# Four reorderings in a two-block network kernel: a convolution ahead of a scan, rotary copies and values exchanged, the first two blocks of an output product paired, score banks released one instruction earlier

## The chip, the cores and the metric

The kernel runs on one core of one Trainium2 chip. The metric is the device time of one execution in microseconds (us). Before the change its median is 3113.05 us over 3 runs (3109.62 to 3114.88).

A core has five engines with their own instruction streams: PE (TensorE, matrix products into the PSUM banks), DVE (VectorE), ACT (ScalarE), POOL (GpSimd) and SP (SyncE, which issues transfers here). Each runs its instructions in the order in which they were written. They are joined only by semaphores: an instruction raises one, another engine waits until it stands at a constant.

## The reference

Two blocks in float32, one after the other, on 1024 tokens of width 1024 (and, in the first, 256 context tokens). Cut to what the change touches:

```
# first block, two such layers
h  = x * (1 + scale) + shift
rk, rv, nk, nv, rq, rg, nq, ng, ... = split(h @ w_in)        # 12 parts
qh = axial_rope(heads(rq)); kh = axial_rope(heads(rk)) / 8   # retention: 6 heads of 64
o  = bidirectional_retention(qh, kh, heads(rv), decays)      # chunks of 128 tokens
s  = concat(q·k in an 8x16 window + bias, q·context)         # neighbourhood attention, 6 heads
y  = softmax(s) @ v * silu(g)
x  = layer_norm(alpha * x + gate * (concat(conv, ret, na) @ w_out))

# second block
z = rms_norm(x) @ w_in
xc = causal_conv4(u_rx) ; r, i = sigmoid(heads(xc) @ w_gates + b)
a = exp(-8 r softplus(-lambda)) ; u = sqrt(1 - a*a) * i * xc
h_t = a_t h_{t-1} + u_t                                      # a scan over the tokens
y_rnn = (h * gelu(u_rg)) @ w_rg_out
merged = gate_pool * y_pool + gate_rnn * y_rnn
x = x + rms_norm(merged @ w_o) ; x = x + rms_norm(ffn(rms_norm(x))) ; ...
```

## The kernel before

**Products.** A float32 product is computed in three passes of a reduced-precision type: high part of the weights by high part of the values, high by low, low by high. The unit of work on PE is a slab: 128 output channels, 8 steps over the 1024 input channels, three passes in each, in columns of 512 (the `slab` function; its matmuls are L643). Before a slab, SP has loaded the raw weights (128x1024), and GpSimd splits them into `w_hi` (L543) and `w_lo` (L547). There are two such pairs of buffers, s = 0 and 1, used in turn, so that GpSimd splits the weights of slab n + 2 as soon as slab n has finished. ScalarE moves results out of PSUM (`evac`, L1386) and makes high parts; VectorE makes low parts. `first_pair` (L681) is a slab function for two slabs at once, whose steps it interleaves with a lag of three. PE, with nothing to do, can run filler products whose result nobody reads (`keep_busy`, L617).

**What sets the order.** There is no scheduler. Each engine's program is written out by hand, stage by stage, and a position in it is a promise that everything ahead of it on that engine comes first.

**Attention (layers 1 and 2).** A unit is 128 queries of two heads. PE writes the scores of unit i into four banks (L955, and L959 for context queries). VectorE takes, for each head, the row maximum with the bias added (L2272, two rows in the trace: the operation and the read of its accumulator), and then writes the maximum with its sign changed (L2274) for ScalarE's exponential. PE may overwrite the banks with the next unit's scores when `nm_ready` is raised, which the sign change does.

**RoPE stage (each layer).** Slabs c = 0 to 5 here hold, at even c, 128 value channels (`VT`), at odd c a gate. ScalarE copies the rotated partner of one of six QK chunks into PSUM (`partners(c)`, four copies L1502), VectorE finishes that chunk (`rope c`, L2170 to L2172), and ScalarE can copy the next when VectorE has done. In between PE turns the value chunks c = 0, 1, 2 (`turn_values`, L787, transposes of `VT`) and VectorE centres them (`centred_values`, L2159, L2160), both by way of the same banks. Slab 4 on PE, which writes to those banks, waits for `vt_used`: two centred chunks. The first values' turn stands in slab 3 and waits for ScalarE's move of `VT` after slab 2.

**Recurrence (second block).** Channel chunks c = 0 to 7. PE alternates slabs: 2c gives the input of the convolution, 2c + 1 the gate's input. For a chunk VectorE does `convolved(c)` (L2616 to L2619, straight from the slab's banks, so slab 2c + 2 waits for it), `gated_input(c)` (L2626 to L2628), `recurred(c)` (memset L2632, L2633, the scan L2634, the product with the gelu L2636) and `low(c)` (L2641). ScalarE does the four sigmoids (L1800 to L1804, from the gate products L1172 that PE slips into the slabs), the high part (L1791), exponential and tanh (L1809, L1810), root (L1815) and gelu (L1824), with table loads in between. Its order around the change: sigmoids(2), high part (1), exponential and tanh (2), root (2), sigmoids(3), gelu(3). Slab 9 waits for gelu(3), whose banks it takes over.

**Output product `merged @ w_o`.** For each half of the tokens eight slabs. The values arrive from VectorE one input channel chunk after another (`g_lo`, L2689), and slab 0 waits for each at its step. Eight filler products stand ahead of it. In the second half a few small products for the norms are slipped into the slabs at given (slab, step) points: `half_columns` (L1241) and `half_rows` (L1250).

Of the kernel before, what the change touches and what calls it, by code (L numbers as in the profile page):

```python
# [8 lines left out]
ALU = mybir.AluOpType  # L9
# [5 lines left out]
KD = D // P  # L15
# [21 lines left out]
MASKED = -1e30  # L37
# [16 lines left out]
G_WO = G_PMIX + 16  # L54
# [31 lines left out]
POST_TOTAL, IN_TOTAL, TERM, INPUT, FACTORS = 3, 4, 5, 6, 7  # L86
TOKENS = [slice(0, 512), slice(512, SEQ)] * 2
# [7 lines left out]
SPLITS = {}  # L95
# [89 lines left out]
def build_kernel(nc, xT, cT, modw, vecs, mats, ropes, rets, bias, s8, s4, s2, rgw, poolw, pooltab, pT, outT):  # L185
    V, A, T, G = nc.vector, nc.scalar, nc.tensor, nc.gpsimd
    with ExitStack() as ctx:
# [120 lines left out]
        def sem(name):  # L308
            sems[name] = ctx.enter_context(nc.semaphore(name))
            return sems[name]  # L310
# [25 lines left out]

        bias_in = [sem("bias_in0"), sem("bias_in1")]
        s_ready, nm_ready = sem("s_ready"), sem("nm_ready")
        p_ready, pt_ready, pt_dve, pt_act = sem("p_ready"), sem("pt_ready"), sem("pt_dve"), sem("pt_act")
# [272 lines left out]
        def _(pe):  # L612
# [67 lines left out]

            def first_pair(g, hi, lo, name, idle, lag=3, segs=(SEC, SEC), slot=2, dead=0, freed=None):  # L681

                def part(s, k):

                    o = s * slot * BANK
                    for wt, xx, n in ((w_hi, hi, 0), (w_hi, lo, 1), (w_lo, hi, 2)):
                        for t0, c0, size in segs[s]:
                            last = T.matmul(ps[:, o + c0:o + c0 + size], wt[s][:, k * P:(k + 1) * P],
                                            xx[:, k, t0:t0 + size], start=(k == 0 and n == 0),
                                            stop=(k == KD - 1 and n == 2))  # L690
                    if k == KD - 1:
                        last.then_inc(slab_done, 1)

                pe.wait_ge(evac_done, g if freed is None else freed)
                keep_busy(dead, idle)
                pe.wait_ge(split_done, g + 1)
                for x in range(KD + lag):
                    if x < KD:
                        pe.wait_ge(sp_lo, SPLITS[name] + x + 1)
                        part(0, x)  # L700
                    if x == lag:
                        pe.wait_ge(split_done, g + 2)
                    if x >= lag:
                        part(1, x - lag)

# [55 lines left out]
            for l in range(2):  # L761
# [175 lines left out]
                def scores(i):  # L937

                    j, t = units[i]
                    if i:  # L940
                        if i == 1:
                            keep_busy(7, 4)
                        pe.wait_ge(nm_ready, 2 * (ub + i))
                    heads = [slice(HD * a, HD * (a + 1)) for a in range(2)]
# [316 lines left out]
            half = [[(0, 0, 512)], [(512, 0, 512)]]  # L1261
            for n in range(KD):
                slab(G_WO + n, n % 2, g_hi, g_lo, KD, half[0], 1, SPLITS["merged"] if n == 0 else None,
                     idle=4 if n == 0 else 0)
            steps = {(0, 3): lambda: half_columns(0, post_sum, POST_TOTAL, post_cols),
                     (1, 0): lambda: half_rows(0, post_inv, 0, post_spread),
                     (6, 0): lambda: half_columns(0, in_sum, IN_TOTAL, in_cols),
                     (6, 6): lambda: half_rows(0, in_inv, 4, in_spread)}
            for n in range(KD):
# [33 lines left out]
            for n in range(KD):  # L1303
                slab(G_LAST + n, n % 2, r_hi, r_lo, KD, half[0], 2, SPLITS["hid2"] if n == 0 else None)
            steps = {(0, 3): lambda: half_columns(2, post_sum, POST_TOTAL, post_cols, sq_g[:, 0, TOKENS[2]]),
                     (1, 0): lambda: half_rows(2, post_inv, 0, post_spread),
                     (6, 0): lambda: half_columns(2, in_sum, IN_TOTAL, in_cols, fft[:, TOKENS[2]]),
                     (7, 0): lambda: half_rows(2, in_inv, 4, in_spread)}
            for n in range(KD):
# [69 lines left out]
        def _(act):  # L1379
# [57 lines left out]
            for l in range(2):  # L1437
# [71 lines left out]
                for c in range(3):  # L1509
                    evac(g0 + 6 + 2 * c, VT[:, c, :], T1, 3)  # L1510
                    if c < 2:
                        partners(3 * c)
                        partners(3 * c + 1)
                    evac_part(g0 + 7 + 2 * c, Y[:, 2 + c, :], ACT.Silu)
                    if c == 1:
                        partners(5)
                    if c == 0:
# [8 lines left out]
                        A.activation(gch[:], lgl[:, 12:18], ACT.Exp, scale=float(P)).then_inc(wtab, 1)  # L1526
                        partners(2)
                for p in range(PAIRS):
# [533 lines left out]
        def _(dve):  # L2062
# [71 lines left out]
            for l in range(2):  # L2134
# [29 lines left out]
                for c in range(6):  # L2164
                    if c in (3, 4):
                        centred_values(c - 3)
                    x = QK[:, c, CTX:]
# [82 lines left out]
                def maxima(i):  # L2250
# [8 lines left out]
                    for a in range(2):  # L2259
# [8 lines left out]
                        else:  # L2268
                            b = zeros(j, 1, a)
                        p, s = [x.rearrange("p (c r) -> p c r", r=ROWS) for x in (probabilities(i, a)[:, :size],  # L2270
                                                                                  ps[:, o:o + size])]
                        own.link(V.tensor_tensor_reduce(out=p, in0=s, in1=b, scale=1.0, scalar=MASKED, op0=ALU.add,  # L2272
                                                        op1=ALU.max, accum_out=m[:, a:a + 1]))
                        V.tensor_scalar(m[:, 2 + a:3 + a], m[:, a:a + 1], -1.0, None, ALU.mult).then_inc(nm_ready, 1)  # L2274
# [376 lines left out]
            for c in range(8):  # L2651
                gated_input(c)
                recurred(c)
                if c + 2 < 8:
                    convolved(c + 2)
                low(c)
# [414 lines left out]
```

## Time and profile before

| what | value |
|---|---|
| median of 3 runs | 3113.05 us (3109.62 to 3114.88) |
| the profiled execution | 3113.23 us, span of its trace 3111.4 us |
| granted PE clock, mean | 0.993 |
| PE busy | 2998.3 us, 96% of the span |
| VectorE, GpSimd, ScalarE busy | 1454.1, 1280.3, 827.4 us |
| attention: layer 1, layer 2 | about 452 to 588 us, 1220 to 1330 us |
| RoPE stages | about 150 to 215 us, 960 to 1005 us |
| recurrence, second scan | about 1623 to 1650 us |
| output product w_o, start | about 2091 us |

The profiled execution is 1.83 us longer than its span: what lies before the first and after the last recorded instruction. In the rows further down a number in square brackets is the time an engine stood idle just before an instruction, with the engine, tile and line that released it.

### The profile page before, as it was taken

Reading aid. Unit: us, or ns where it says so; the run is one execution under the profiler, and the core shown is the slowest. Engines: PE = TensorE matmul, PEld = TensorE weight load, DVE = VectorE, ACT = ScalarE, POOL = GpSimd, SP = SyncE. Lnnn points to the kernel's source line nnn. Section 1 sums busy time; section 2 is a strip of 40 time slices with the busy share of each in tenths; the row PEclk is TensorE's granted clock in tenths of the full one; section 3 lists DMA queues with packets and bytes.
Section 4 is the critical chain, followed back from the end, with each engine's and each line's share of the span. In section 5 each row is a group of like instructions: output and inputs, shape, how many; then the busy total and the mean of one; then the engine's idle time right before and its main releaser. Section 6 shows DMA issues by size and latency. Waiting matters only on the chain.

```text
span 3111.4 us, 41011 instructions
## 1 busy us (share of the span) xinstructions
PE 2998.3 (96%) x16710; PEld 2451.0 (79%) x16710; DVE 1454.1 (47%) x1845; ACT 827.4 (27%) x1142; POOL 1280.3 (41%) x637
## 2 busy tenths in 40 slices
PE   7999998999999999999989999999999999999999
PEld 5887876788877787777767888777888888888877
DVE  3154418428725422924777402453662144144457
ACT  2141215302234122511566411114310011001252
POOL 2232220026652333036663444456743333443663
PEclk9999999999999999999999999999999999999999
DMA  6210111333231011113321111114411111111422
GB/s 243 85 35 15 41 31 49 114 116 136 65 136 41 15 36 50 60 67 95 122 88 41 48 48 51 41 53 137 142 54 51 50 47 47 47 48 48 149 75 81
DMA packets 69299, 225.54 MB, mean 72 GB/s; under 512 B 8608, under 2 KB 10400, under 8 KB 69152
## 3 DMA queue, kind: packets, MB, share of 16 engines
q1 hardware_dynamic: 47712, 162.55, 16.5%
q10 hardware_dynamic: 21440, 60.87, 5.3%
q8 instruction: 112, 1.84, 0.2%
q14 instruction: 35, 0.29, 0.0%
HBM read 206.62 MB, written 16.78 MB: 72 GB/s over the span
## 4 chain that ended last, share of the span: by engine, by line
PE 67%; issue 12%; DVE 8%; POOL 6%; DMA 4%; ACT 2%; POOLq 0%; SPq 0%; ACTq 0%; DVEq 0%
PE ps L643 59%; DMA raw<-s 3%; DVE Sb L2272 3%; POOL w_hi L543 3%; POOL w_lo L547 3%; PE ps L955 2%; PE ps L869 1%; DMA sinT<-ropes 1%; PE ps L787 0%; PE ps L875 0%; DVE g_lo L2689 0%; PE ps L891 0%; PE ps L846 0%; DVE st L2274 0%; DVE ST L2217 0%
## 5 line engine op out<-in xcount | busy, mean ns | idle before, releaser
L543 POOL TENSOR_TENSOR w_hi<-raw,pool_zero 128x1024 fp32r<-128x1024 f32 (+2 forms) x298 | 533.4, 1792 | 1733.7 <-PE ps L643 1639.5
L547 POOL TENSOR_TENSOR w_lo<-raw,w_hi 128x1024 fp32r<-128x1024 f32 (+2 forms) x298 | 712.1, 2392 | 22.0
L643 PE MATMUL ps<-g_hi,w_hi 128*128 128x512 f32 x1696 | 569.0, 395 | 17.8 <-DVE xc L2619 5.7
L643 PE MATMUL ps<-g_lo,w_hi 128*128 128x512 f32 x1696 | 562.3, 391 | 0.0
L643 PE MATMUL ps<-g_hi,w_lo 128*128 128x512 f32 x1696 | 539.6, 390 | 1.8 <-POOL w_lo L547 1.8
L643 PE MATMUL ps<-h_hi,w_hi 128*128 128x512 f32 (+1 forms) x1496 | 418.2, 371 | 2.5 <-DVE Y L2303 1.4
L643 PE MATMUL ps<-h_lo,w_hi 128*128 128x512 f32 (+1 forms) x1496 | 407.8, 364 | 0.0
L643 PE MATMUL ps<-h_hi,w_lo 128*128 128x512 f32 (+1 forms) x1496 | 394.8, 364 | 2.3 <-POOL w_lo L547 2.3
L643 PEld LDWEIGHTS ps<-g_hi,w_hi 128*128 128x128 f32 x1696 | 318.7, 188 | 94.8 <-issue 8.5
L643 PEld LDWEIGHTS ps<-g_hi,w_lo 128*128 128x128 f32 x1696 | 319.1, 188 | 69.6 <-POOL w_lo L547 2.6
L643 PEld LDWEIGHTS ps<-g_lo,w_hi 128*128 128x128 f32 x1696 | 319.7, 188 | 66.7 <-issue 0.5
L643 PEld LDWEIGHTS ps<-h_hi,w_hi 128*128 128x128 f32 x1496 | 255.3, 188 | 58.1 <-issue 10.0
L643 PEld LDWEIGHTS ps<-h_hi,w_lo 128*128 128x128 f32 x1496 | 254.6, 188 | 50.3 <-POOL w_lo L547 3.5
L643 PEld LDWEIGHTS ps<-h_lo,w_hi 128*128 128x128 f32 x1496 | 254.7, 188 | 46.9
L643 PE MATMUL ps<-r_hi,w_hi 128*128 128x512 f32 x576 | 188.3, 390 | 1.1 <-DVE r_lo L2837 0.8
L643 PE MATMUL ps<-r_lo,w_hi 128*128 128x512 f32 x576 | 187.8, 389 | 0.0
L643 PE MATMUL ps<-r_hi,w_lo 128*128 128x512 f32 x576 | 180.0, 389 | 0.0
L643 PEld LDWEIGHTS ps<-r_hi,w_hi 128*128 128x128 f32 x576 | 108.1, 188 | 24.2 <-DVE r_lo L2837 1.3
L643 PEld LDWEIGHTS ps<-r_hi,w_lo 128*128 128x128 f32 x576 | 108.0, 188 | 22.6 <-POOL w_lo L547 0.2
L643 PEld LDWEIGHTS ps<-r_lo,w_hi 128*128 128x128 f32 x576 | 108.1, 188 | 22.3
L2758 DVE TENSOR_TENSOR ps<-ps,token_scale 128x1024 f32<-128x1024 f32 (+1 forms) x27 | 30.0, 1111 | 196.0 <-PE ps L643 196.0
L1951 ACT ACTIVATE ffc<-ffc,vec 128x1024 f32<-128x1024 f32 (+1 forms) x27 | 28.5, 1057 | 310.4 <-DVE ffc L2767 310.4
(393 smaller groups left out, 3353.5 us busy)
## 6 DMA issues: line engine op xcount, KB each, us to landing
raw<-s SPq DMA_DIRECT2D x263, 512.0 KB, 3.5
modring<-modw ACTq DMA_DIRECT2D x32, 512.0 KB, 4.5
modfirst<-modw SPq DMA_DIRECT2D x4, 1024.0 KB, 18.0
modfirst<-modw ACTq DMA_DIRECT2D x4, 1024.0 KB, 24.7
x_saved<-Y ACTq DMA_DIRECT2D x1, 4096.0 KB, 15.1
x_part<-x_saved ACTq DMA_DIRECT2D x2, 2048.0 KB, 9.2
x_saved<-Y ACTq DMA_DIRECT2D x2, 2048.0 KB, 8.7
B<-x_saved ACTq DMA_DIRECT2D x1, 4096.0 KB, 14.0
```

What stands on the lines that cost most here:

```text
L543: last = G.tensor_tensor(hi, weights, none, ALU.add)
L547: last = G.tensor_tensor(lo, weights, hi.bitcast(F32), ALU.subtract)
L643: last = T.matmul(ps[:, o + c0:o + c0 + size], wt[s][:, k * P:(k + 1) * P], xx[:, k, t0:t0 + size], start=(x == 0 and n == 0), stop=(x == ...
L869: T.matmul(ps[r, c:c + P], ST[r, d, STATE_AT[d](n), :], qw[i % 2][r, d, t * P:(t + 1) * P], start=(t == 0 and x == 0), stop=False, skip_gr ...
L955: last = T.matmul(ps[:, o:o + size], QK[r, 3 + j, q0:q0 + P], QK[r, j, k0:k0 + size], start=True, stop=True)
L1951: A.activation(ffc[:, cs], ffc[:, cs], ACT.Gelu_apprx_tanh, bias=bias).then_inc(ff_gelu, 1)
L2272: own.link(V.tensor_tensor_reduce(out=p, in0=s, in1=b, scale=1.0, scalar=MASKED, op0=ALU.add, op1=ALU.max, accum_out=m[:, a:a + 1]))
L2758: own.link(V.tensor_tensor(gate, gate, token_scale[:, cs], ALU.mult))
```

## The change

It has five parts.

1. **Score banks.** The row maxima raise a semaphore of their own, `s_read`, when they have read the banks; PE's next scores wait for that instead of for the sign change.
2. **Convolution ahead of the scan.** `convolved(3)`, which stood behind `recurred(1)` on VectorE, stands in front of it. The other chunks keep their order.
3. **Values ahead of partners.** On ScalarE `partners(2)` moves from the end of the table work of c = 0 to behind the move of `VT` for c = 1. On VectorE `centred_values(0)` moves from in front of rope 3 to in front of rope 2; `centred_values(1)` stays in front of rope 4. Both layers run this code.
4. **Output product.** The first two slabs of the first half go through `first_pair` with a new argument `ready=6`: steps 0 to 5 of slab 0, steps 0 to 5 of slab 1, then 6 and 7 of each. The filler products ahead of them go.
5. **Norm products.** Four of them move to a later (slab, step).

```diff
-            def first_pair(g, hi, lo, name, idle, lag=3, segs=(SEC, SEC), slot=2, dead=0, freed=None):
+            def first_pair(g, hi, lo, name, idle, lag=3, segs=(SEC, SEC), slot=2, dead=0, freed=None, ready=0):
...
-                for x in range(KD + lag):
-                    if x < KD:
+                if ready:
+
+                    steps = [(s, x) for r in (range(ready), range(ready, KD)) for s in range(2) for x in r]
+                else:
+                    steps = [(s, x - lag * s) for x in range(KD + lag) for s in range(2) if 0 <= x - lag * s < KD]
+                for s, x in steps:
+                    if s == 0:
                         pe.wait_ge(sp_lo, SPLITS[name] + x + 1)
-                        part(0, x)
-                    if x == lag:
+                    elif x == 0:
                         pe.wait_ge(split_done, g + 2)
-                    if x >= lag:
-                        part(1, x - lag)
+                    part(s, x)
...
-                        pe.wait_ge(nm_ready, 2 * (ub + i))
+                        pe.wait_ge(s_read, 2 * (ub + i))
...
-            for n in range(KD):
-                slab(G_WO + n, n % 2, g_hi, g_lo, KD, half[0], 1, SPLITS["merged"] if n == 0 else None,
-                     idle=4 if n == 0 else 0)
+            first_pair(G_WO, g_hi, g_lo, "merged", 0, segs=(half[0], half[0]), slot=1, ready=6)
+            for n in range(2, KD):
+                slab(G_WO + n, n % 2, g_hi, g_lo, KD, half[0], 1)
...
-                     (6, 0): lambda: half_columns(0, in_sum, IN_TOTAL, in_cols),
-                     (6, 6): lambda: half_rows(0, in_inv, 4, in_spread)}
+                     (6, 6): lambda: half_columns(0, in_sum, IN_TOTAL, in_cols),
+                     (7, 4): lambda: half_rows(0, in_inv, 4, in_spread)}
...
-                     (6, 0): lambda: half_columns(2, in_sum, IN_TOTAL, in_cols, fft[:, TOKENS[2]]),
-                     (7, 0): lambda: half_rows(2, in_inv, 4, in_spread)}
+                     (7, 0): lambda: half_columns(2, in_sum, IN_TOTAL, in_cols, fft[:, TOKENS[2]]),
+                     (7, 6): lambda: half_rows(2, in_inv, 4, in_spread)}
...
                     evac(g0 + 6 + 2 * c, VT[:, c, :], T1, 3)
-                    if c < 2:
-                        partners(3 * c)
-                        partners(3 * c + 1)
+                    for x in ((0, 1), (2, 3, 4), ())[c]:
+                        partners(x)
...
-                        partners(2)
...
                 for c in range(6):
-                    if c in (3, 4):
-                        centred_values(c - 3)
+                    if c in (2, 4):
+                        centred_values(c // 2 - 1)
...
-                        own.link(V.tensor_tensor_reduce(out=p, in0=s, in1=b, scale=1.0, scalar=MASKED, op0=ALU.add,
-                                                        op1=ALU.max, accum_out=m[:, a:a + 1]))
+                        V.tensor_tensor_reduce(out=p, in0=s, in1=b, scale=1.0, scalar=MASKED, op0=ALU.add,
+                                               op1=ALU.max, accum_out=m[:, a:a + 1]).then_inc(s_read, 1)
+                        dve.wait_ge(s_read, 2 * (ub + i) + a + 1)
...
                 gated_input(c)
+                if c == 1:
+                    convolved(3)
                 recurred(c)
-                if c + 2 < 8:
+                if c != 1 and c + 2 < 8:
                     convolved(c + 2)
```

In the recurrence, VectorE's program from the end of `gated_input(1)` to `low(1)`, first before, then after (`B_89` holds chunk-wide temporaries, `C_93` the gelu, `xc_102` the convolution's result, `ps` the banks):

```order
L2628 TENSOR_TENSOR B_89<-B_89,xc_102 128x1024
L2632 MEMSET B_89 128x1 [waits rnn_mult,dve_step]
L2633 TENSOR_TENSOR B_89<-B_89 128x1024 [waits dve_step]
L2634 SCALAR_TENSOR_TENSOR B_89<-B_89 128x1024 [waits dve_step]
L2636 TENSOR_TENSOR B_89<-B_89,C_93 128x1024 [waits gelu_done,dve_step]
L2616 TENSOR_SCALAR xc_102<-ps,vec 128x1024 [waits slab_done]
L2618 SCALAR_TENSOR_TENSOR xc_102<-ps,vec,xc_102 128x1023 [waits dve_step]
L2618 SCALAR_TENSOR_TENSOR xc_102<-ps,vec,xc_102 128x1022 [waits dve_step]
L2619 SCALAR_TENSOR_TENSOR xc_102<-ps,vec,xc_102 128x1021 [waits dve_step]
L2641 TENSOR_TENSOR r_lo<-B_89,r_hi 128x1024 [waits sp_hi]
```

```order
L2631 TENSOR_TENSOR B_89<-B_89,xc_102 128x1024
L2619 TENSOR_SCALAR xc_102<-ps,vec 128x1024 [waits slab_done,dve_step]
L2621 SCALAR_TENSOR_TENSOR xc_102<-ps,vec,xc_102 128x1023 [waits dve_step]
L2621 SCALAR_TENSOR_TENSOR xc_102<-ps,vec,xc_102 128x1022 [waits dve_step]
L2622 SCALAR_TENSOR_TENSOR xc_102<-ps,vec,xc_102 128x1021 [waits dve_step]
L2635 MEMSET B_89 128x1 [waits rnn_mult]
L2636 TENSOR_TENSOR B_89<-B_89 128x1024 [waits dve_step]
L2637 SCALAR_TENSOR_TENSOR B_89<-B_89 128x1024 [waits dve_step]
L2639 TENSOR_TENSOR B_89<-B_89,C_93 128x1024 [waits gelu_done,dve_step]
L2644 TENSOR_TENSOR r_lo<-B_89,r_hi 128x1024 [waits sp_hi]
```

The four instructions of the convolution, which read the banks, now stand ahead of the memset, the two products and the scan. The lines are three further down after the change.

In the RoPE stage, ScalarE's program from the end of the table work (`gch`) on, before and after (`ps<-QK` are partner copies, `VT<-ps` the move of the values):

```order
L1526 ACTIVATE gch<-lg 128x6 [waits act_step]
L1502 ACTIVATE ps<-QK 32x1024 [waits rope_done,evac_done]
L1502 ACTIVATE ps<-QK 32x1024 x3
L1386 ACTIVATE VT<-ps 128x1280 [waits slab_done]
L1502 ACTIVATE ps<-QK 32x1024 [waits rope_done,evac_done]
L1502 ACTIVATE ps<-QK 32x1024 x3
L1502 ACTIVATE ps<-QK 32x1024 [waits rope_done,evac_done]
L1502 ACTIVATE ps<-QK 32x1024 x3
```

```order
L1529 ACTIVATE gch<-lg 128x6 [waits act_step]
L1390 ACTIVATE VT<-ps 128x1280 [waits slab_done]
L1506 ACTIVATE ps<-QK 32x1024 [waits rope_done,evac_done]
L1506 ACTIVATE ps<-QK 32x1024 x3
L1506 ACTIVATE ps<-QK 32x1024 [waits rope_done,evac_done]
L1506 ACTIVATE ps<-QK 32x1024 x3
L1506 ACTIVATE ps<-QK 32x1024 [waits rope_done,evac_done]
L1506 ACTIVATE ps<-QK 32x1024 x3
```

One group of four copies, `partners(2)`, has changed places with the move of `VT`.

On VectorE in the same stage, from rope 2 (before) and from the first centring (after) to the second centring (`rope_tmp`, `QK`: rope; `value_sums`, `Vt`: centring):

```order
L2170 TENSOR_TENSOR rope_tmp<-ps,sinT 128x1024 [waits rope_done,rot_ready]
L2171 TENSOR_TENSOR QK<-QK,cosT 128x1024 [waits dve_step]
L2172 TENSOR_TENSOR QK<-QK,rope_tmp 128x1024 [waits dve_step]
L2159 TENSOR_REDUCE value_sums<-ps 128x20 [waits vt_ready]
L2160 SCALAR_TENSOR_TENSOR Vt<-value_sums,ps 128x10x128 [waits dve_step]
L2170 TENSOR_TENSOR rope_tmp<-ps,sinT 128x1024 [waits rope_done,rot_ready]
L2171 TENSOR_TENSOR QK<-QK,cosT 128x1024 [waits dve_step]
L2172 TENSOR_TENSOR QK<-QK,rope_tmp 128x1024 [waits dve_step]
L2159 TENSOR_REDUCE value_sums<-ps 128x20 [waits vt_ready]
L2160 SCALAR_TENSOR_TENSOR Vt<-value_sums,ps 128x10x128 [waits dve_step]
```

```order
L2161 TENSOR_REDUCE value_sums<-ps 128x20 [waits vt_ready]
L2162 SCALAR_TENSOR_TENSOR Vt<-value_sums,ps 128x10x128 [waits dve_step]
L2172 TENSOR_TENSOR rope_tmp<-ps,sinT 128x1024 [waits rope_done,rot_ready]
L2173 TENSOR_TENSOR QK<-QK,cosT 128x1024 [waits dve_step]
L2174 TENSOR_TENSOR QK<-QK,rope_tmp 128x1024 [waits dve_step]
L2172 TENSOR_TENSOR rope_tmp<-ps,sinT 128x1024 [waits rope_done,rot_ready]
L2173 TENSOR_TENSOR QK<-QK,cosT 128x1024 [waits dve_step]
L2174 TENSOR_TENSOR QK<-QK,rope_tmp 128x1024 [waits dve_step]
L2161 TENSOR_REDUCE value_sums<-ps 128x20 [waits vt_ready]
L2162 SCALAR_TENSOR_TENSOR Vt<-value_sums,ps 128x10x128 [waits dve_step]
```

The first centring is one rope earlier; the second is where it was, behind rope 3.

## Rows read from the trace of the kernel before

**Rows 1.** The page, part 1: busy time, share of the span and instructions.

```profile
PE 2998.3 (96%) x16710; PEld 2451.0 (79%) x16710; DVE 1454.1 (47%) x1845; ACT 827.4 (27%) x1142; POOL 1280.3 (41%) x637
```

**Rows 2.** Waits of PE, whole span: engine line <- releaser: total us, times, longest.

```profile
PE ps L955 <- DVE st L2274: 24.1, 44, 1.7
...
PE ps L1241 <- DVE fft L2711: 0.6, 1, 0.6
```

**Rows 3.** Timeline, VectorE, attention of layer 1: start, length, operation [wait before].

```profile
570.49 0.08 DVE L2272 DVE_READ_ACCUMULATOR2_ANT st<- 128x1 f32 x1
570.61 0.15 DVE L2274 TENSOR_SCALAR st<-st 128x1 f32<-128x1 f32 x1
...
572.22 1.27 DVE L2272 CUSTOM_DVE_ANT_1 Sb<-ps,biasA 128x640 f32<-128x640 f32 x1 [0.23 <-PE ps L955]
```

**Rows 4.** Waits of VectorE, whole span, the row maxima's.

```profile
DVE Sb L2272 <- PE ps L955: 29.2, 30, 10.7
```

**Rows 5.** Timeline, VectorE, recurrence: scan of chunk 0, scan and product of chunk 1.

```profile
1604.54 3.87 DVE L2634 TENSOR_TENSOR_SCAN B<-B,second_gate 128x1024 f32<-128x1024 f32 x1
...
1626.24 2.29 DVE L2634 TENSOR_TENSOR_SCAN B<-B 128x1024 f32<-128x1024 f32 x1
1628.56 1.22 DVE L2636 TENSOR_TENSOR B<-B,C 128x1024 f32<-128x1024 f32 x1
```

**Rows 6.** Timeline, GpSimd, recurrence: two pieces of weight splits.

```profile
1606.33 4.27 POOL L547 TENSOR_TENSOR w_lo<-raw,w_hi 128x1024 fp32r<-128x1024 f32 x1
...
1629.44 2.10 POOL L543 TENSOR_TENSOR w_hi<-raw,pool_zero 128x1024 fp32r<-128x1024 f32 x1 [6.87 <-PE ps L643]
```

**Rows 7.** Timeline, ScalarE, recurrence, from chunk 1's high part on.

```profile
1630.59 1.06 ACT L1791 ACTIVATE r_hi<-B 128x1024 fp32r<-128x1024 f32 x1
...
1634.02 1.13 ACT L1810 ACTIVATE B<-B,lru_c 128x1024 f32<-128x1024 f32 x1
...
1638.78 1.06 ACT L1815 ACTIVATE B<-B 128x1024 f32<-128x1024 f32 x1 [2.33 <-DVE B L2627]
...
1643.00 1.11 ACT L1800 ACTIVATE B<-ps,vec 64x1024 f32<-64x1024 f32 x1 [1.85 <-PE ps L1172]
...
1648.81 1.03 ACT L1824 ACTIVATE C<-ps 128x1024 f32<-128x1024 f32 x1
```

**Rows 8.** Timeline, PE, recurrence: the first product of slab 8.

```profile
1635.05 1.22 PE L643 MATMUL ps<-g_hi,w_hi 128*128 128x512 f32 x2 [5.69 <-DVE xc L2619]
```

**Rows 9.** Windows, recurrence: busy us by engine (instructions), granted clock, DMA.

```profile
1635.00:1637.00 2.00, 1.95 (x5) 1.56 (x6) 1.87 (x2) 1.43 (x2) 0.00 (x0) 0.50 0.83 258
1637.00:1639.00 2.00, 2.00 (x7) 1.60 (x6) 1.97 (x3) 0.22 (x1) 0.00 (x0) 0.62 0.01 4
```

**Rows 10.** Timeline, ScalarE, RoPE stage of layer 1: four copies of one chunk.

```profile
174.14 4.12 ACT L1502 ACTIVATE ps<-QK 32x1024 f32<-32x1024 f32 x4
```

**Rows 11.** Timeline, PE, layer 1: the first products of slab 4.

```profile
189.31 0.75 PE L643 MATMUL ps<-h_hi,w_hi 128*128 128x512 f32 x3
```

**Rows 12.** Timeline, PE, layer 2: turn of the first values, slab 4.

```profile
969.82 2.39 PE L787 MATMUL ps<-cm,VT 128*128 128x128 f32 x10 [4.47 <-ACT VT L1386]
...
983.56 0.74 PE L643 MATMUL ps<-h_hi,w_hi 128*128 128x512 f32 x3
```

**Rows 13.** Timeline, VectorE, RoPE stage of layer 2.

```profile
981.81 1.49 DVE L2160 SCALAR_TENSOR_TENSOR Vt<-value_sums,ps 128x1280 f32<-128x1280 f32 x1
...
985.88 3.38 DVE L2171 TENSOR_TENSOR QK<-QK,cosT 128x1024 f32<-128x1024 f32 x1
```

**Rows 14.** Timeline, PE, output product: slab 0's seventh step, slab 3's first.

```profile
2103.55 0.79 PE L643 MATMUL ps<-g_hi,w_hi 128*128 128x512 f32 x1 [5.53 <-DVE g_lo L2689]
...
2118.72 0.39 PE L643 MATMUL ps<-g_hi,w_hi 128*128 128x512 f32 x1
```

**Rows 15.** Timeline, GpSimd, output product: end of slab 1's and slab 2's splits.

```profile
2094.37 3.26 POOL L547 TENSOR_TENSOR w_lo<-raw,w_hi 128x1024 fp32r<-128x1024 f32 x1
...
2108.53 2.38 POOL L547 TENSOR_TENSOR w_lo<-raw,w_hi 128x1024 fp32r<-128x1024 f32 x1
```

More of the change, by code:

```diff
@@ L337, in build_kernel @@
         bias_in = [sem("bias_in0"), sem("bias_in1")]
+        s_read = sem("s_read")
         s_ready, nm_ready = sem("s_ready"), sem("nm_ready")
```

## The prediction

> **What bounds the kernel now.** I read the page's busy times first: PE is busy 96% of the span [rows 1], so the time is PE's work plus the holes in it. The next view is the list of PE's waits, and the reader is to look there for waits that the change touches. One is spread out, the scores behind the sign change of the maxima, 24.1 us in 44 places, and one is a crumb of 0.6 us in front of a norm product [rows 2]. Three are single holes, read from PE's timeline: 5.69 us in the recurrence [rows 8], 4.47 us in layer 2 [rows 12], 5.53 us at the output product [rows 14]. The last views are the timelines of VectorE, ScalarE and GpSimd round each hole, because a hole can be closed only as far as the next wait of PE allows.
>
> **Score banks.** The bank can be given back when the second accumulator read ends, at 570.49 + 0.08 = 570.57, and not when the sign change ends, at 570.61 + 0.15 = 570.76 [rows 3]. So PE's scores may start 0.19 us earlier. That helps where VectorE then stands waiting for PE's scores, as it does for 0.23 us ahead of the next maximum, at 572.22 [rows 3]. Such waits occur 30 times [rows 4]. I leave out the first one of each layer, a long wait for the stage to begin. 28 x 0.19 = 5.3 us are gained. Where the unit has a bias to prepare, VectorE doesn't wait, and nothing is gained. At the least it is 0 (PE's own work or ScalarE's exponential takes over), at the most 28 x 0.23 = 6.4 and a short clock drop, some 8. I take 5.3.
>
> **Convolution ahead of the scan.** The scan of chunk 1 began at 1626.24 with a product of 1.22 and a memset in front, so the convolution now begins at about 1624.9. It took from the end of chunk 1's product, 1628.56 + 1.22 = 1629.78 [rows 5], to PE's release at 1635.05 [rows 8], 5.2 us. It now ends at 1630.1, and slab 8 starts 4.9 us earlier. The granted clock after the hole was 0.50 in the first two microseconds and 0.62 in the next two [rows 9], that is the low level of 1.2 GHz part of the time. The loss is 0.50 x 2 + 0.38 x 2 = 1.8 us, and it goes too. Slab 8 lasted from 1635.05 to 1649.84; without the 1.8 it takes 13.0 and ends at 1643.1.
>
> But slab 9 cannot follow. It waits for the gelu of chunk 3, which ended at 1648.81 + 1.03 = 1649.84 [rows 7], just in time. That gelu stands at the end of a ScalarE chain that starts with the high part of the product of chunk 1, and this product is now behind the convolution. Four instructions of VectorE moved back: a memset, a product (1.22), the scan (2.29), a product (1.22) [rows 5].
>
> They also come to lie beside GpSimd's split of weights, which starts at 1629.44 with an instruction of 2.10 [rows 6]; before, only the convolution lay there, which reads PSUM. What such company costs is seen in chunk 0: there the scan took 3.87 instead of 2.29 [rows 5], and the split beside it 4.27 [rows 6] against 2.38 for one alone [rows 15]. Either engine's instruction is longer by about the time the other one is still running. I therefore let them alternate: first piece of the split to 1631.5, product to 1632.7, second piece to 1635.0, scan to 1637.2, product to 1638.4. That is 8.6 us later than before.
>
> On ScalarE the high part starts there (it had been 0.8 late at 1630.59, because of the sigmoids), and to the end of the tanh it is 1634.02 + 1.13 - 1630.59 = 4.6 us [rows 7]: 1643.0. Two VectorE instructions follow (1.2 each), with a piece of slab 10's split between them, since slab 8 has just ended: 3.1 + 1.2, to 1647.3. From the root's start to the gelu's end it was 1649.84 - 1638.78 = 11.1, of which 1.85 was waiting for PE [rows 7], so 9.2 now: 1656.6. Slab 9 starts 6.8 us later than before, after 13 us without work, and pays the clock's 1.8 again. Term: +8.5. Ends: without any blocking by GpSimd the product ends 5.2 later, at 1635.0, the root can start at 1642.1, the gelu ends at 1651.3, +1.5 without the clock; if GpSimd wins each start, two more pieces of split, +11. Nothing later gives it back, since PE has no hole in the rest of the stage.
>
> The Trainium skill, page "SBUF — State Buffer", section "SBUF: two separate sides", says that VectorE and GpSimd share a pair of ports as an exclusive lock: whichever starts first, if the VectorE instruction has two inputs in SBUF, keeps the pair for its whole length, and the other blocks. The trace agrees, with 3.87 for 2.29. By that rule the term is the +8.5 above; by a mere sharing of bandwidth it would lie nearer to +3.
>
> **Values ahead of partners, layer 1.** PE did not wait here before. Now `partners(2)` follows the move of VT, which ended at 174.14 [rows 10], and each round of four copies (4.12) and a rope (three instructions of 1.2, with gaps 3.8 to 4.0) takes 8.1. Two rounds end at 190.2. The second centring follows at 2 x 1.5 = 3.0, to 193.2. Slab 4, which started at 189.31 [rows 11], needs it: +3.9, and a part of a clock drop, taken as 1.0, estimated from the 1.8 after a longer hole. Term: +4.9, ends 2.5 and 6.
>
> **The same, layer 2.** The move of VT no longer stands behind four copies, 4.12 us. PE's turn starts at 965.7 and not at 969.82 [rows 12], and its slab loses no clock behind the hole (about 1.3 of the 13.7 us to slab 4 at 983.56): PE would be at slab 4 at 978.2. But there it needs the second centring. Copies to 969.8, rope 2 to 973.6, copies to 977.9, rope 3 alone to 981.6, centring to 984.6: later than the 983.30 at which it ended, 981.81 + 1.49 [rows 13]. Slab 3's end also starts a split at 978.3, now beside rope 3, where 985.88 shows such an instruction at 3.38 instead of 1.22 [rows 13]. With two of them rope 3 ends at 985.1, and the centring at 988.1. Slab 4 starts at 988.1 instead of 983.56, +4.5, and 1.8 for the clock. Term: +6.3, ends 0 and 8. The hole of 4.47 is not closed but moved 12 us on and doubled.
>
> **Output product.** Before, slab 0 had done six steps when it waited until 2103.55 for the seventh value [rows 14]. Now six steps of slab 1 stand there, 18 matmuls at 0.23, 4.1 us, possible from 2094.37 + 3.26 = 2097.63, when slab 1's split is done [rows 15]: they end at 2101.8, inside the hole. The remaining steps of both end at about 2106.8. Late next is slab 2's split, which can start only when slab 0 ends, 2105.5. Before it was done at 2108.53 + 2.38 = 2110.9 [rows 15]; now, at 2.0 and 2.4, at 2109.9. Slab 2 starts its last passes there, and slab 3 begins at 2114.6, not 2118.72 [rows 14]: -4.1. Ends: -1, if the clock falls in the two short holes left, and -6. The filler products cost nothing where they stood, since the hole behind them was longer, and nothing by going.
>
> **Norm products.** Two had no wait; one waited 0.6 [rows 2], which goes: -0.6, ends 0 and -1.
>
> **Sum.** 8.5 + 4.9 + 6.3 - 4.1 - 0.6 - 5.3 = +9.7 us on the profiled execution of 3113.23 us, which stands 0.2 above the median: 3122.9, in round numbers 3123.
>
> **Rivals.**
>
> 1. The waits only move, and the engines do not block each other: recurrence +1.5, layer 1 +3.9, layer 2 +1.2, the rest -10.0. Sum -3.4, 3110. For it: centring and convolution read PSUM, and only a few instructions meet a split. Against it: the long instructions beside splits in chunk 0.
>
> 2. The holes close, and nothing is late next: faster. The place is slab 9. It decides from the point at which the gelu of chunk 3 ends before slab 8 does, at 1643.1. Then the recurrence gives 4.9 + 1.8 = 6.7 us, layer 2 5.4 (to 978.2), layer 1 nothing, and with 10.0 from the rest it is -22, 3091. For it: each part does remove the wait it names. Against it: ScalarE's order is fixed, and the gelu ended within 0.1 us of PE's need.
>
> 3. GpSimd wins each start, so that VectorE waits for two pieces of a split where I let it wait for one. Recurrence +11, layer 1 +6, layer 2 +8, with -10.0: +15, 3128. The lock of the Trainium skill's page "SBUF — State Buffer" (the same section) goes to whichever starts first and so allows this order as well.
>
> 4. The score banks give nothing, since another loop of the unit (products or exponential) is as long: 5.3 more than the forecast, 3128. For it: PE's list has other waits in that stage; against it, VectorE stands idle 28 times for PE alone.
>
> **How the numbers follow.** Forecast 0.58, rival 1 0.20, rival 2 0.07, rivals 3 and 4 together 0.15. A measurement of this kernel can tell 0.2%, 6.2 us, from no change: the band is 3106.8 to 3119.3. Rival 1 lies inside it, and so does the low end of the forecast (both clock drops and part of the blocking absent), 0.05: same 0.25. Rival 2 gives faster 0.07. The rest is slower, 0.68. The range reaches from rival 1 at 3110 to rivals 3 and 4 at 3129. The forecast's own range is 3116 to 3128.
>
> **What would show it.** In the profile after: PE's wait for the convolution is gone, and a wait of 8 to 14 us for the gelu stands at slab 9, at about 1643 to 1656; the scan of chunk 1 is over 3 us long or starts late; PE waits at slab 4 for the centred values in both layers, about 4 and 10 us, while the wait for VT in layer 2 is gone; slab 2 of the output product waits for its split some 3 us; the scores' waits fall by about 5 us in sum. The prediction is wrong if slab 9 starts before 1649.8, or if slab 4 of layer 2 starts before 983.6 counted from the same points.

## The result, and the profile after

The changed kernel takes 3126.26 us (median of 5 runs, 3123.29 to 3129.18) against 3113.05 us. The ratio is 1.0042, 95% interval [1.0032, 1.0053]: slower by 13 us, between 10 and 16.5. The forecast was 3123 in a range of 3110 to 3129. The profiled execution took 3123.29 us, the fastest of the five, with a span of 3121.5 us.

Busy times first (the page, part 1). They answer to [rows 1] and are as they were, so the time is in PE's holes:

```profile
PE 2994.5 (96%) x16702; PEld 2446.6 (78%) x16702; DVE 1458.2 (47%) x1845; ACT 827.2 (27%) x1142; POOL 1281.6 (41%) x637
```

PE's waits of the whole span in the changed kernel (engine, line <- releaser: total us, times, longest), which answer to [rows 2]:

```profile
PE ps L959 <- DVE st L2274: 18.9, 22, 1.5
...
PE ps L644 <- ACT C L1826: 14.2, 2, 12.5
PE ps L644 <- DVE Vt L2162: 13.0, 2, 9.3
...
PE ps L689 <- DVE g_lo L2694: 1.7, 2, 1.5
```

One entry is new, the second centred values (L2162), and one has grown, the gelu (L1826), whose longest wait of 12.5 is chunk 3's. The waits for the scores' banks fell from 44 to 22, and from 24.1 us to 18.9, and the one in front of a norm product is gone from the list.

To place the loss I set the start of each of GpSimd's 632 arithmetic instructions against the same one before, both counted from the start of their span. Both kernels have them in the same order, nearly all are weight splits, and a split is released by the end of a slab, so their offsets are PE's progress. Worked out from both traces, in us:

| stage | offset at its start | at its end | gathered there | forecast |
|---|---|---|---|---|
| start of the kernel, to 75 us | 0 | -1.8 | -1.8 | no change there |
| RoPE stage, layer 1 | -1.8 | +3.7 | +5.5 | +4.9 |
| attention, layer 1 | +3.7 | +0.2 | -3.5 | with layer 2: -5.3 |
| to the next stage | +0.2 | +1.2 | +1.0 | no change there |
| RoPE stage, layer 2 | +1.2 | +7.8 | +6.6 | +6.3 |
| attention, layer 2 | +7.8 | +6.0 | -1.8 | (above) |
| to the recurrence | +6.0 | +4.3 | -1.7 | no change there |
| recurrence | +4.3 | +13.2 | +9.0 | +8.5 |
| output product | +13.2 | +11.0 | -2.2 | -4.1 |
| to the last split | +11.0 | +10.1 | -0.9 | -0.6 |

The edited rows sum to +12.7, the rows without an edit to -2.5, and both together, rounding apart, to the 10.1 by which the two spans differ. The rows without an edit show what one profile is worth, and part of it is the granted clock. The -1.7 ahead of the recurrence is gathered at one place (1430 us in the kernel before), behind a wait of 3.5 us for `g_lo` that stands in both kernels: behind it the clock is at 0.50 for some 3 us in the kernel before, and at 1.00 in the changed one. In attention of layer 1 the kernel before has such a stretch at 543 us and the changed kernel has none. The kernel with the pair alone (below), whose attention is unedited, has none there either and gathers -1.6, so about half of the -3.5 need not be the edit's.

**Recurrence.** PE after, timeline (start, length, [wait before]); it answers to [rows 8]:

```profile
1634.43 0.72 PE L644 MATMUL ps<-g_hi,w_hi 128*128 128x512 f32 x2 [0.82 <-DVE xc L2622]
...
1660.31 1.22 PE L644 MATMUL ps<-g_hi,w_hi 128*128 128x512 f32 x2 [12.55 <-ACT C L1826]
```

Slab 8 waits 0.82 us and not 5.69, and slab 9 waits 12.55. VectorE's product, scan and product of chunk 1, and the product with the tanh of chunk 2 (answering to [rows 5]):

```profile
1634.43 2.23 DVE L2636 TENSOR_TENSOR B<-B 128x1024 f32<-128x1024 f32 x1
1636.70 4.37 DVE L2637 TENSOR_TENSOR_SCAN B<-B 128x1024 f32<-128x1024 f32 x1
1641.10 1.22 DVE L2639 TENSOR_TENSOR B<-B,C 128x1024 f32<-128x1024 f32 x1
...
1648.22 2.80 DVE L2630 SCALAR_TENSOR_TENSOR B<-B 128x1024 f32<-128x1024 f32 x1
```

GpSimd's split beside them ([rows 6]):

```profile
1633.69 1.90 POOL L544 TENSOR_TENSOR w_hi<-raw,pool_zero 128x1024 fp32r<-128x1024 f32 x1 [6.87 <-PE ps L644]
1635.66 3.26 POOL L548 TENSOR_TENSOR w_lo<-raw,w_hi 128x1024 fp32r<-128x1024 f32 x1
```

The product takes 2.23 us and the scan 4.37, where they took 1.22 and 2.29 alone. The first ends at 1636.66, 1.07 after the split's first piece; the scan ends at 1641.07, 2.15 after its second. So the two engines do alternate. ScalarE's chain from there ([rows 7]):

```profile
1642.36 1.06 ACT L1793 ACTIVATE r_hi<-B 128x1024 fp32r<-128x1024 f32 x1 [7.54 <-DVE B L2639]
...
1651.05 1.06 ACT L1817 ACTIVATE B<-B 128x1024 f32<-128x1024 f32 x1 [2.82 <-DVE B L2630]
...
1659.23 1.02 ACT L1826 ACTIVATE C<-ps 128x1024 f32<-128x1024 f32 x1
```

The high part waits 7.54 us for the product, the root 2.82, and the gelu ends at 1660.25, on which slab 9 starts. The granted clock then (windows: busy us by engine, granted clock, DMA; answering to [rows 9]):

```profile
1660.00:1662.00 2.00, 1.70 (x4) 1.41 (x5) 1.93 (x3) 1.96 (x3) 0.00 (x0) 0.50 0.00 0
1664.00:1666.00 2.00, 2.00 (x6) 1.54 (x5) 1.87 (x3) 1.98 (x2) 0.00 (x0) 0.50 0.00 0
1666.00:1667.00 1.00, 1.00 (x5) 0.83 (x4) 0.97 (x1) 0.13 (x1) 0.00 (x0) 0.84 0.00 0
```

It is 0.50, the level of 1.2 GHz, for nearly 6 us behind a wait of 12.55, where it was about 3.5 behind a wait of 5.69.

**RoPE stages.** PE in both layers ([rows 11, 12]):

```profile
191.39 1.14 PE L644 MATMUL ps<-h_hi,w_hi 128*128 128x512 f32 x3 [3.67 <-DVE Vt L2162]
...
967.27 1.31 PE L791 MATMUL ps<-cm,VT 128*128 128x128 f32 x10 [0.72 <-ACT VT L1390]
...
989.06 1.43 PE L644 MATMUL ps<-h_hi,w_hi 128*128 128x512 f32 x3 [9.32 <-DVE Vt L2162]
```

In layer 2 the turn of the first values waits 0.72 us and not 4.47, and slab 4 then 9.32. In layer 1 slab 4, which had no wait, waits 3.67. VectorE in layer 2, rope 3 and the second centring ([rows 13]):

```profile
980.78 2.02 DVE L2173 TENSOR_TENSOR QK<-QK,cosT 128x1024 f32<-128x1024 f32 x1
982.83 3.25 DVE L2174 TENSOR_TENSOR QK<-QK,rope_tmp 128x1024 f32<-128x1024 f32 x1
...
987.51 1.49 DVE L2162 SCALAR_TENSOR_TENSOR Vt<-value_sums,ps 128x1280 f32<-128x1280 f32 x1
```

Rope 3's last two instructions take 2.02 and 3.25 beside a split; the centring ends at 989.00, and PE goes on at 989.06.

**Output product.** PE ([rows 14]); 2110.91 is slab 1's first step, 2116.79 slab 0's seventh, 2121.08 and 2123.44 slab 2, 2129.71 slab 3's first:

```profile
2110.91 0.50 PE L689 MATMUL ps<-g_hi,w_hi 128*128 128x512 f32 x1 [0.84 <-POOL w_lo L548]
...
2116.79 0.50 PE L689 MATMUL ps<-g_hi,w_hi 128*128 128x512 f32 x1 [1.49 <-DVE g_lo L2694]
...
2121.08 0.47 PE L644 MATMUL ps<-g_hi,w_hi 128*128 128x512 f32 x1 [0.73 <-POOL w_hi L544]
...
2123.44 1.02 PE L644 MATMUL ps<-g_hi,w_lo 128*128 128x512 f32 x2 [1.19 <-POOL w_lo L548]
...
2129.71 0.39 PE L644 MATMUL ps<-g_hi,w_hi 128*128 128x512 f32 x1
```

The hole of 5.53 us is now five short ones, and the clock falls at the last of them:

```profile
2123.00:2127.00 4.00, 3.56 (x9) 2.78 (x10) 0.00 (x0) 0.00 (x0) 3.92 (x3) 0.59 1.01 415
```

### The profile page after: what moved, and what is told of

It is laid out like the page before. It is cut to its first block, busy times and chain, and to the rows that moved or that the text cites. A ratio compares the mean times of both kernels' runs of the same rounds, so it can differ in the third digit from the quotient of the medians.

```text
span 3121.5 us, 40994 instructions
## 1 busy us (share of the span) xinstructions
PE 2994.5 (96%) x16702; PEld 2446.6 (78%) x16702; DVE 1458.2 (47%) x1845; ACT 827.2 (27%) x1142; POOL 1281.6 (41%) x637
## 4 chain that ended last, share of the span: by engine, by line
PE 65%; issue 13%; DVE 9%; POOL 7%; DMA 4%; ACT 3%; POOLq 0%; SPq 0%; ACTq 0%; DVEq 0%
PE ps L644 57%; DMA raw<-s 3%; POOL w_hi L544 3%; DVE Sb L2274 3%; POOL w_lo L548 3%; PE ps L959 1%; PE ps L873 1%; DMA sinT<-ropes 1%; PE ps L879 0%; PE ps L895 0%; PE ps L850 0%; ACT ps L1506 0%; DVE ST L2219 0%; PE ps L920 0%; PE ps L1326 0%
## 5 line engine op out<-in xcount | busy, mean ns | idle before, releaser
L644 PE MATMUL ps<-g_hi,w_hi 128*128 128x512 f32 x1680 | 562.1, 394 | 20.7 <-ACT C L1826 14.2
L644 PE MATMUL ps<-g_lo,w_hi 128*128 128x512 f32 x1680 | 555.3, 390 | 0.0
```

## The experiments

Each ran on a chip beside the kernel before, whose medians there were 3112.18 us (27 runs, with the first four) and 3112.58 us (23 runs, with the others). Ratios are to that kernel. The changed kernel did not run there: "less than the changed kernel" is a difference of two medians, each taken beside its own runs of the kernel before, which differ by up to 0.9 us.

### The convolution behind the scan again

```diff
                 gated_input(c)
-                if c == 1:
-                    convolved(3)
                 recurred(c)
-                if c != 1 and c + 2 < 8:
+                if c + 2 < 8:
                     convolved(c + 2)
```

> The changed kernel with one part undone: the fourth chunk's convolution stands behind the scan of chunk 1 again, as before the change. Theory (the convolution ahead of the scan makes VectorE's scan and ScalarE's gelu of chunk 3 late, and slab 9 waits for them): the offset of about 8.9 us that the two traces gather between slab 8 and slab 9 goes, so 3126.3 - 8.9 = about 3117, and PE waits 5.7 us for the convolution at slab 8 again and not at slab 9. Rival (the offset comes from a later stage or from an unlucky start, and the place of the convolution is neutral): 3124 to 3128.

Measured: 3115.38 us, ratio 1.0010 [1.0002, 1.0019], 10.9 less than the changed kernel (10.0 by the ratios). From the list of PE's waits:

```profile
PE ps L644 <- DVE xc L2622: 5.7, 1, 5.7
```

The old wait is back, and the gelu's entry of 12.55 is gone. The offset that the recurrence gathers against the kernel before is -0.2, where it was +9.0. The theory holds, the rival falls.

### Both centrings one rope earlier

```diff
-                    if c in (2, 4):
-                        centred_values(c // 2 - 1)
+                    if c in (2, 3):
+                        centred_values(c - 2)
```

> The changed kernel with the second centring of the values also one rope earlier (in front of rope 3, as the first is in front of rope 2); all else as changed. Theory (slab 4 waits only because the second centring stayed behind rope 3, which the copies moved back): no wait at slab 4 in either layer, so about 5 us less in layer 1, and in layer 2 slab 4 starts about 9 us earlier, of which some 1 to 3 are lost to the move of the third values, which stands behind the fifth partner copies. Sum 12 to 15 us less than the changed kernel, about 3112. Rival (the late copies themselves are the cost, by way of the ropes and the keys that wait for them): the wait reappears at the turn of the third values or at the keys, and less than 5 us are gained.

Measured: 3109.32 us, ratio 0.9986 [0.9977, 0.9995], 17 less than the changed kernel, somewhat more than expected. PE in layer 2, the turns of the first and third values:

```profile
960.10 1.31 PE L791 MATMUL ps<-cm,VT 128*128 128x128 f32 x10 [0.40 <-ACT VT L1390]
...
992.37 1.31 PE L791 MATMUL ps<-cm,VT 128*128 128x128 f32 x10 [1.64 <-ACT VT L1390]
```

No wait is left at slab 4 in either layer. The third values' turn has the expected new wait, 1.64. Layer 1's stage now gathers 0.0 against the kernel before, layer 2's -3.7. So the part that copies values ahead is a gain in itself; what cost was that one centring of two stayed behind.

### The split held back

```diff
-            for g0, turns, places in runs(CUTS + (6, LAYER_AT[1] + 6)):
+            for g0, turns, places in runs(CUTS + (6, LAYER_AT[1] + 6, G_RNN + 8, G_RNN + 10)):
...
                         pool.wait_ge(slab_done, g - 1)
+                        if g0 == G_RNN + 8 and x == 1:
+                            pool.wait_ge(rnn_mult, 6)
                         split(x % 2, k, g, g0 in (0, G_HEAD, LAYER_AT[1]))
```

> The changed kernel with GpSimd's split for slab 9 held back until ScalarE has taken the root of chunk 2, so that it no longer runs beside VectorE's product, scan and product of chunk 1. Theory (VectorE's instructions with two inputs in SBUF and GpSimd's split exclude one another): the product takes 1.2 and not 2.2 us, the scan 2.3 and not 4.4; the next chunk's product with the tanh 1.2 and not 2.8, slab 9 starts 4 to 5 us earlier than in the changed kernel, time about 3122. Rival (these instructions are long for another reason, their operands' places or PE's traffic): durations and time stay, 3126.

Measured: 3119.97 us, ratio 1.0022 [1.0012, 1.0033], 6.3 less than the changed kernel. The same four VectorE instructions:

```profile
1635.17 1.23 DVE L2638 TENSOR_TENSOR B<-B 128x1024 f32<-128x1024 f32 x1
1636.43 2.29 DVE L2639 TENSOR_TENSOR_SCAN B<-B 128x1024 f32<-128x1024 f32 x1
1638.75 1.22 DVE L2641 TENSOR_TENSOR B<-B,C 128x1024 f32<-128x1024 f32 x1
...
1645.87 1.22 DVE L2632 SCALAR_TENSOR_TENSOR B<-B 128x1024 f32<-128x1024 f32 x1
```

They take 1.23, 2.29, 1.22 and 1.22, and only GpSimd's start was changed. PE's slab 9:

```profile
1656.38 1.22 PE L646 MATMUL ps<-g_hi,w_hi 128*128 128x512 f32 x2 [7.90 <-ACT C L1828]
```

Its wait falls from 12.55 to 7.90, by 4.65. That the split's company makes these instructions long is shown, by its removal. Over the recurrence this kernel gathers +3.1 where the changed kernel gathers +9.0, so the company was 5.9 of the part's 9.0 us, 4.65 of them wait.

### The gelu early

```diff
                 gate_sigmoids(c)
-                if c >= 3:
+                if c >= 4:
                     gelu(c)
                 rnn_high(c - 1)
+                if c == 2:
+                    gelu(3)
```

> The changed kernel with the gelu of chunk 3 moved on ScalarE from behind the sigmoids of chunk 3 to right behind the high part of chunk 1. Theory V (VectorE's serial chain of chunk 1 is what is late, the gelu only the place where it shows): slab 9 starts some 12 us earlier, but then waits, half way, at the gate products of chunk 4 for VectorE's fifth convolution, and 0 to 2 us are gained: 3124 to 3126. Theory G (the gelu's place in ScalarE's order is the whole cost): about 10 us less, 3116.

Measured: 3124.15 us, ratio 1.0036 [1.0024, 1.0049]. Slab 9 starts without a wait, and half way PE stands at the gate products of chunk 4:

```profile
1669.26 3.79 PE L1176 MATMUL ps<-B,rgwt 64*128 64x512 f32 x8 [11.03 <-DVE B L2624]
```

The wait of 12.55 has become one of 11.03, for the fifth convolution on VectorE. Theory V holds: the gelu was where the lateness showed, and VectorE's chain what was late.

### Both repairs

The first two edits together.

> The changed kernel with both repairs: the convolution behind the scan of chunk 1 again, and both centrings one rope earlier. Theory (the two costs are separate holes of PE in separate stages): the gains add, 10.9 us from the first and 17 from the second, 3126.3 - 28 = about 3098 to 3100, below the kernel before by some 12. Rival (the stages share a limit, or part of either gain was luck of the run): 3105 or more.

Measured: 3102.0 us, ratio 0.9962 [0.9949, 0.9974], 24 less than the changed kernel and about 11 less than the kernel before. The gains add, if not quite in full: 10.9 + 17 were 28, and the median lies between the theory's 3100 and the rival's 3105. The missing 4 us are within what the medians of 5 to 11 runs can tell. This version beats both.

### The score banks alone

The two lines of `s_read`, in the kernel before.

> The kernel before with the score banks' part alone. Forecast of the prediction's term: -5.3 us, from 28 waits of 0.19 us. The two traces suggest 6 to 7 in the attention stages of both layers. Theory: 3112.2 - 5 to 7 = 3105 to 3107. Rival (another loop of the unit takes over): no change, 3111 to 3113.

Measured: 3109.57 us, ratio 0.9987 [0.9978, 0.9996], that is -4.0 us by the ratio (-3.0 by the medians) with an interval of -6.9 to -1.2. The median lies between the theory's 3107 and the rival's 3111. VectorE's waits for scores ahead of a maximum ([rows 4]; the changed kernel has the same three numbers):

```profile
DVE Sb L2273 <- PE ps L956: 21.9, 6, 10.7
```

Of 30 waits 6 are left. The term of -5.3 lies in the interval, while this kernel's own trace gathers -3.8 and -3.4 in the two stages, 1.6 of the first without need of the edit, as said above.

### The pair alone

The edits of `first_pair` and the output product, in the kernel before.

> The kernel before with the paired first blocks of the output product alone. The prediction's term was -4.1 us; the trace after gives 1.8 between the first split of this product and slab 3's start, and shows four short waits and a fallen clock at slab 2, where the prediction had one wait. Theory (the hole is turned into short ones and a clock drop): -1 to -2.5 us, 3110 to 3111. Rival (the term holds, and the trace's offset is the scatter of one run): -4, 3108.

Measured: 3112.13 us, ratio 0.9997 [0.9989, 1.0006]: no change that can be told from none, with -3.4 to +1.9 as its bounds. The median is above both expectations, and the theory's is the nearer. Its trace has the same short waits as the changed kernel's:

```profile
2101.46 0.50 PE L688 MATMUL ps<-g_hi,w_hi 128*128 128x512 f32 x1 [1.50 <-DVE g_lo L2692]
...
2105.76 0.47 PE L643 MATMUL ps<-g_hi,w_hi 128*128 128x512 f32 x1 [0.75 <-POOL w_hi L543]
...
2108.12 0.74 PE L643 MATMUL ps<-g_hi,w_lo 128*128 128x512 f32 x2 [1.20 <-POOL w_lo L547]
```

The clock does not fall here at slab 2, and slab 3 begins 3.8 us earlier than before (2112.83 set back by the offset at the product's start, -2.1 us, is 2114.9), close to the forecast. But then PE waits at slab 4, for a split that GpSimd could not start because the raw weights had not landed:

```profile
2112.83 0.39 PE L643 MATMUL ps<-g_hi,w_hi 128*128 128x512 f32 x1
...
2120.45 0.73 PE L643 MATMUL ps<-g_hi,w_lo 128*128 128x512 f32 x2 [1.09 <-POOL w_lo L547]
```

```profile
2116.06 1.89 POOL L543 TENSOR_TENSOR w_hi<-raw,pool_zero 128x1024 fp32r<-128x1024 f32 x1 [3.67 <-DMA raw<-s]
```

The DMA engines are full at the time (share 1.03, 419 GB/s from 2108 to 2112 us; 1.02 and 420 in the kernel before), with a transfer of 4096 KB from `x_saved` beside the weights. That this transfer is what delays them is likely, not shown.

The split offsets gather -2.4 across the product. All eight traces with this part gather -2.2 to -2.5 there: the clock falls at slab 2 in two of them (the changed kernel's and the one with both centrings early), and the other six wait 1.0 to 1.1 us at slab 4. A trace without the part (the score banks alone) gathers -0.9, so what one profile is worth is of like size. The -4.1 lies outside the interval; that the gain is 1 to 2.5 is likely, not shown.

### Both repairs and the split of slab 8 held back

```diff
+                        if g0 == G_RNN + 8 and x == 0:
+                            pool.wait_ge(sp_tmp, TEMPS["rnn"] + 2)
```

> As the kernel with both repairs, and GpSimd's split for slab 8 held back until VectorE has written chunk 1's product, so that VectorE's two instructions ahead of the scan, 2.70 and 3.29 us beside that split before the change, run alone, and the split runs beside the convolution, which reads the banks. Theory (they exclude one another, and chunk 1's chain on VectorE sets slab 8's start): these take 1.2 each, slab 8 starts 3 to 3.6 us earlier, slab 9 is then held by the gelu of chunk 3, and 1 to 2 us are gained over the kernel with both repairs. Rival (the split is late for slab 8 instead): no gain or a loss of up to 2 us.

Measured: 3101.87 us, ratio 0.9964 [0.9951, 0.9977], the same as without the hold. The two VectorE instructions ran alone, as meant:

```profile
1607.62 1.23 DVE L2631 TENSOR_TENSOR B<-B 128x1024 f32<-128x1024 f32 x1
1608.88 1.23 DVE L2632 SCALAR_TENSOR_TENSOR B<-B 128x1024 f32<-128x1024 f32 x1
```

PE's slabs 8 and 9:

```profile
1621.50 1.22 PE L646 MATMUL ps<-g_hi,w_hi 128*128 128x512 f32 x2 [2.15 <-DVE xc L2624]
...
1637.58 0.73 PE L646 MATMUL ps<-g_hi,w_hi 128*128 128x512 f32 x2 [1.29 <-ACT C L1828]
```

The hole of 5.69 is 2.15 and 1.29, and against the profile with both repairs the recurrence gathers -3.6, against the kernel before -2.3. The rest lies in the profile with both repairs, whose recurrence is ordered as before and yet gathers +1.3, with a longer low clock behind the hole (last section). The medians don't show a gain. Whether 2 us are gained stays open: the scatter of the runs (3097 to 3104 without the hold, 3097 to 3103 with it) is larger.

## Why the prediction was right, point by point

- **Convolution ahead of the scan.** Right in mechanism and size: +8.5 forecast, +9.0 gathered, 10 to 11 in the times. The wait forecast at 8 to 14 us came as 12.55. The page "SBUF — State Buffer" of the Trainium skill, section "SBUF: two separate sides", calls the pair of ports an exclusive lock that is held for a whole instruction. The trace agrees: 4.37 for a scan that takes 2.29 with the split moved away. Rival 1, in which nothing blocks, falls by that. The clock's loss was taken as 1.8 again and was about 3 (0.50 for 6 us). That the longer wait made it larger is not shown: behind the old wait of 5.69 the low clock lasted 3.0 us in one trace and 6.2 in another (last section).
- **Values ahead of partners.** +4.9 and +6.3 forecast, +5.5 and +6.6 gathered. The step on the second centring held in both layers: slab 4 started on it to 0.1 us, and with it moved the waits went.
- **Score banks.** -5.3 forecast, about the same gathered (-3.5 and -1.8), -4.0 in the times. The near match of the trace is in part luck, because up to 1.6 of it is a fall of the clock that the kernel before had and the changed one had not. The mechanism held: of VectorE's 30 waits for scores 24 went, with 7.3 us of waiting.
- **Output product.** This term was mis-sized: -4.1 forecast, -2.2 gathered, about -0.9 in the times. Its steps came out nearly as worked out. Set back by the offset at the product's start (13.2 us), slab 1 begins at 2097.7 (2097.6 forecast), its six steps end at 2102.1 (2101.8), inside the hole, and slab 2's split is done at 2110.2 (2109.9). The step that failed is the last, that slab 3 follows 4.7 us later and nothing takes the gain back. In the changed kernel the granted clock falls to 0.59 over 4 us, and slab 3 begins at 2116.5 instead of 2114.6: the end of the range that reckoned with a clock drop, -1, was nearer. In the kernel with the pair alone, where the clock doesn't fall, slab 3 begins at 2114.9, and slab 4 then waits 1.1 us for weights that land late. The prediction asked what is late at slab 2 and not what is late after it.
- **Norm products.** The wait of 0.6 went. The time it gave is not shown: that stage gathers -0.9, and two kernels without the edit (the score banks alone, the pair alone) gather +1.6 there, with a stretch of low clock at 2972 us that neither the kernel before nor the changed one has.
- **Rivals 3 and 4.** GpSimd and VectorE took turns, as the forecast had it, and GpSimd did not win each start. The score banks gave their gain, so no other loop of the unit took over.
- **Rival 2** (nothing late next, 3091) was excluded by ScalarE's fixed order, as argued. Moving the gelu as well did not help, since VectorE's chain was late behind it. The best version, with both repairs, reached 3102, without the convolution ahead of the scan.
- **The sum** was +9.7. The edited stages of the one profile gather +12.7, and the medians differ by 13.2 with an interval of 10 to 16.5. Of the 3.0 that the forecast lacks, 1.9 is the output product, 0.9 the RoPE stages and 0.5 the recurrence; the norm products gave 0.3 more than forecast. That the forecast of 3122.9 meets the profiled execution (3123.29) to 0.4 is luck: the unedited stages of that profile gave 2.5 back.

## What to carry to other kernels

A hole of an engine is worth what separates it from the next thing that is late: ask for the slab after the hole what its own semaphore waits for, and whether the edit moves that producer back. Where an engine's program is a fixed list, bringing one result forward pushes all between its old and its new place back, together with whatever other engines run beside them at the new time. When a hand-over needs two results of the same kind, move both or neither. And when the next late thing is found, ask the same question once more behind it: at the output product it was the weights of the slab after.

## What the runs showed of the hardware that was not expected

- VectorE's scan (two inputs in SBUF) is held up by GpSimd's 128x1024 split instructions just as its products are, 4.37 against 2.29 us, and the split's second piece is longer by the same token (3.26 against 2.38). VectorE's instructions whose main input is in PSUM show nothing of it (the convolution's first instruction 1.33 to 1.35 us, with a split beside it or without).
- How long the granted clock stays at 0.50 (the level of 1.2 GHz) behind a wait does not follow from the wait alone. It was 4.8 us behind one of 9.32 and 6.0 behind 12.55, but also 6.0 behind the 5.53 of the output product before. Behind the same wait of 5.69 it was 3.5 in the kernel before, 3.0 in the one with the convolution back, and 6.2 in the one with both repairs, and these two recurrences gather -0.2 and +1.3. Windows of the latter two and of the kernel before, in this order (column 'granted clock' is the third from the right):

```profile
1639.00:1643.00 4.00, 3.81 (x11) 3.05 (x12) 3.83 (x5) 1.66 (x3) 0.00 (x0) 0.60 0.43 131
...
1628.00:1632.00 4.00, 3.98 (x9) 3.14 (x10) 3.83 (x4) 1.65 (x3) 0.00 (x0) 0.50 0.40 131
1632.00:1636.00 4.00, 4.00 (x14) 2.74 (x14) 3.84 (x4) 2.09 (x2) 0.00 (x0) 0.72 0.00 0
...
2104.00:2108.00 4.00, 4.00 (x11) 2.94 (x11) 0.71 (x1) 1.08 (x2) 1.44 (x1) 0.50 0.53 141
```

- The clock fell at slab 2 of the output product behind five waits of 0.25 to 1.49 us in two of the eight traces with the pair, and not in the other six, which have the same waits.
